# Expert results summed by the scatter into one DRAM row per token, in a hybrid decoder layer

## What was changed

The scatter adds to its destination instead of writing to it. There is one DRAM row per token, stored once from `X1` before the first scatter, and at the end one row per token is loaded instead of four. The pairwise sums on GpSimd and the three sums on VectorE per token tile are gone. The loads of the norm's scale and shift move from behind the first token tile's loads to behind the second's.

```diff
-        t[:, tt, :, 1] = tok[:, None] * TOPK + np.arange(TOPK)
+        t[:, tt, :, 1] = tok[:, None]
...
-        y_rows = nc.dram_tensor("y_rows", (SEQ * TOPK, D), F32, kind="Internal").ap()
+        total_rows = nc.dram_tensor("total_rows", (SEQ, D), F32, kind="Internal").ap()
...
             sp.dma_start(b_pg[1], b_ple_gate[:, 512:1024]).then_inc(ld_ple, 16)
+            for t in range(NT):
+                sp.wait_ge(ple_read, t + 1)
+                sp.dma_start(total_rows[t * P:(t + 1) * P, :], X1[:, t, :]).then_inc(st_total, 16)
...
             sp.wait_ge(y_sent, (n_extra + NE) * 16)
             for t in range(NT):
-                rows = y_rows[t * P * TOPK:(t + 1) * P * TOPK, :].rearrange("(p k) n -> p k n", k=TOPK)
-                for k in range(TOPK):
-                    if (t, k) == (3, 2):
-                        sp.wait_ge(ln_mv, NT + 1)
-                    sp.dma_start(y_in(t, k), rows[:, k, :]).then_inc(ld_y[t][k // 2], 16)
-                if t == 0:
+                sp.dma_start(X1[:, t, :], total_rows[t * P:(t + 1) * P, :]).then_inc(ld_total[t], 16)
+                if t == 1:
                     sp.dma_start(LN2[:, 0, :], ln2_g.partition_broadcast(P)).then_inc(ld_ln, 16)
                     sp.dma_start(LN2[:, 1, :], ln2_b.partition_broadcast(P)).then_inc(ld_ln, 16)
...
-            add_ple(0)
             for t in range(NT):
-                row = X1[:, t, :]
-                dve.wait_ge(ld_y[t][1], 32)
-                for k in (2, 3):
-                    link(V.tensor_tensor(row, row, y_in(t, k), ALU.add))
-                dve.wait_ge(fin_pair, t + 1)
-                link(V.tensor_tensor(row, row, y_in(t, 0), ALU.add))
-                if t:
-                    add_ple(t)
+                dve.wait_ge(ld_total[t], 16)
+                add_ple(t)
...
-                G.indirect_dma_start(y_rows, bass.IndirectOffsetOnAxis(d_idx[:, 0:1].bitcast(U32), 0), y_t, None,
-                                     bounds_check=SEQ * TOPK - 1, oob_is_err=False).then_inc(y_sent, 16)
+                G.indirect_dma_start(total_rows, bass.IndirectOffsetOnAxis(d_idx[:, 0:1].bitcast(U32), 0), y_t, None,
+                                     bounds_check=SEQ - 1, oob_is_err=False, compute_op=ALU.add
+                                     ).then_inc(y_sent, 16)
...
             gather(2, slots[:, 2, 0:1])
+            pool.wait_ge(st_total, 16 * NT)
...
-            def pair(t):
-                pool.wait_ge(ld_y[t][0], 32)
-                G.tensor_tensor(y_in(t, 0), y_in(t, 0), y_in(t, 1), ALU.add).then_inc(fin_pair, 1)
...
-            pair(0)
-            pair(1)
             for t in range(NT - 1):
                 shift(t)
-                if t + 2 < NT:
-                    pair(t + 2)
```

More of the change, by code:

```diff
@@ L176, in hybrid_layer @@
         LN2 = W[:, 8 * TW:9 * TW].rearrange("p (k n) -> p k n", k=2)
-        def y_in(t, k):
-            tile = ((0, 1), (2, 3), (9, 10), (11, 0))[t][k // 2]
-            return W[:, tile * TW + (k % 2) * D:tile * TW + (k % 2 + 1) * D]
         C = sb("C", [P, C_TOTAL])
@@ L256, in hybrid_layer @@
         ld_bias, ld_xslot, st_out = (sem(n) for n in ("ld_bias", "ld_xslot", "st_out"))
-        ld_y = [[sem(f"ld_y{t}_{pair}") for pair in range(2)] for t in range(NT)]
+        ld_total = [sem(f"ld_total{t}") for t in range(NT)]
+        st_total = sem("st_total")
         (split_done, x_hi, x_lo, wi_hi, wi_lo, proj_done, evac_done, conv_done, ba_split, ba_mm, ba_rows, ba_done, silu_done,
@@ L280, in hybrid_layer @@
          act_ready, at_mm, ah_ready, al_ready, y_evac, y_sent, dg_ready, gi_ready,
-         fin_pair, fin_rstd, fin_scaled, fin_times, fin_done, pool_steps) = (sem(n) for n in (
+         fin_rstd, fin_scaled, fin_times, fin_done, pool_steps) = (sem(n) for n in (
             "xg_zero gathered xgt_mm xh_ready xl_ready hi_ready lo_ready hi_used w_used h_read sig_ready "
             "act_ready at_mm ah_ready al_ready y_evac y_sent dg_ready gi_ready "
-            "fin_pair fin_rstd fin_scaled fin_times fin_done pool_steps").split())
+            "fin_rstd fin_scaled fin_times fin_done pool_steps").split())
         block = ctx.enter_context(nc.Block())
```

## The program it belongs to

```python
xt = x.reshape(t, d)                                  # t = 512 tokens, d = 1024
top_val, top_idx = lax.top_k(logits, 4)               # 4 of 32 experts per token
gates = softmax(top_val)
# each expert, in blocks of 128 rows gathered from xt:
hgu = xblk @ w_gate_up[e] + b_gate_up[e]
act = (clip(up) + 1.0) * (gate * sigmoid(1.702 * gate))
yb  = act @ w_down[e] + b_down[e]
y   = segment_sum(yb * buf_gate[:, None], buf_tok)    # sum of the 4 results of a token
...
ple = sigmoid(x @ w_ple_gate + b) * (p @ w_ple_proj)
x   = layer_norm(alpha * x + y + ple, ln2_g, ln2_b)
```

## The kernel as it stood

| | before |
|---|---|
| time, median of 3 runs | 1758.53 us (1757.94 to 1760.44) |
| the profiled execution: time, span | 1761.11 us, 1759.3 us |
| PE busy | 1660.3 us (94%) |
| DVE busy | 1337.6 us (76%) |
| ACT busy | 1020.8 us (58%) |
| POOL busy | 182.4 us (10%) |
| chain that ended last: PE, DVE, DMA | 86%, 5%, 2% |
| scatters `y_rows<-ET`: count, median from issue to landing | 32, 6.2 us |

### Profiler output for the unedited kernel

One profiled execution on the slowest core, in us unless ns is written; L12 is line 12 of the kernel. 1 busy time (PEld: TensorE's weight loads), 2 busy tenths in 40 slices (PEclk: granted clock), 3 DMA queues, 4 the chain that ended last, 5 costly groups with the idle time before them and its releaser, 6 DMA issues.

```text
span 1759.3 us, 21515 instructions
## 1 busy us (share of the span) xinstructions
PE 1660.3 (94%) x7508; PEld 1280.0 (73%) x7508; DVE 1337.6 (76%) x1021; ACT 1020.8 (58%) x831; POOL 182.4 (10%) x180
## 2 busy tenths in 40 slices
PE   5998977989898999999999999999999999999995
PEld 4775746974345788888888888888888888888862
DVE  5257634633335889999999999999999999999948
ACT  3234355021114677777777777777777777777733
POOL 0000102000030010111100100100010100111006
PEclk8999998999987899999999999999999999999998
DMA  7311013005406699999999999999999999999854
GB/s 239 100 51 46 1 73 119 0 1 203 182 3 260 256 370 376 359 362 376 372 363 377 356 375 371 365 360 364 366 376 374 362 371 369 363 379 369 320 186 187
DMA packets 105573, 470.55 MB, mean 267 GB/s; under 512 B 19634, under 2 KB 19762, under 8 KB 72340
## 3 DMA queue, kind: packets, MB, share of 16 engines
q1 hardware_dynamic: 95812, 453.28, 68.3%
q0 software_dynamic: 9728, 16.83, 2.6%
HBM read 463.34 MB, written 23.76 MB: 277 GB/s over the span
## 4 chain that ended last, share of the span: by engine, by line
PE 86%; DVE 5%; ACT 2%; DMA 2%; SPq 2%; issue 1%; POOL 1%; DVEq 0%; POOLq 0%; ACTq 0%
PE PS L811 27%; PE PS L816 13%; PE PS L829 13%; PE PS L837 6%; PE PS L479 5%; PE PS L703 3%; PE PS L796 3%; PE PS L477 3%; PE PS L806 2%; PE PS L505 1%; PE PS L618 1%; PE PS L608 1%; PE PS L619 1%; PE PS L487 1%; POOL dispatch_table L1726 1%
## 5 line engine op out<-in xcount | busy, mean ns | idle before, releaser
L1574 DVE TENSOR_TENSOR WR<-W,w_hi 128x2048 fp32r<-128x2048 f32 x383 | 865.5, 2289 | 89.6 <-ACT w_hi L1141 85.7
L1141 ACT ACTIVATE w_hi<-W 128x2048 fp32r<-128x2048 f32 x383 | 726.6, 1919 | 175.0 <-PE PS L811 149.4
L811 PE MATMUL PS<-w_hi,xh 128*128 128x512 f32 x1024 | 279.6, 395 | 0.0
L811 PE MATMUL PS<-w_hi,xl 128*128 128x512 f32 x1024 | 275.4, 391 | 0.0
L816 PE MATMUL PS<-WR,xh 128*128 128x512 f32 x1024 | 274.7, 390 | 0.0
L811 PEld LDWEIGHTS PS<-w_hi,xh 128*128 128x128 f32 x1024 | 190.7, 189 | 52.4 <-issue 14.4
L811 PEld LDWEIGHTS PS<-w_hi,xl 128*128 128x128 f32 x1024 | 193.3, 189 | 40.9
L816 PEld LDWEIGHTS PS<-WR,xh 128*128 128x128 f32 x1024 | 192.7, 188 | 40.8
L829 PE MATMUL PS<-w_hi,ah 128*128 128x512 f32 x512 | 161.7, 397 | 2.5 <-DVE al L1607 2.5
L829 PE MATMUL PS<-w_hi,al 128*128 128x512 f32 x512 | 158.9, 392 | 0.0
L837 PE MATMUL PS<-WR,ah 128*128 128x512 f32 x512 | 137.7, 391 | 0.0
(11 more groups left out here) (282 smaller groups left out, 1825.9 us busy)
## 6 DMA issues: line engine op xcount, KB each, us to landing
W<-in_w_gate_up_dram SPq DMA_DIRECT2D x256, 1024.0 KB, 6.4
W<-in_w_down_dram SPq DMA_DIRECT2D x128, 1024.0 KB, 6.9
W<-in_w_in_dram SPq DMA_DIRECT2D x6, 2048.0 KB, 9.2
W<-y_rows SPq DMA_DIRECT2D x16, 512.0 KB, 10.3
W<-in_w_out_dram SPq DMA_DIRECT2D x1, 4096.0 KB, 12.9
W<-in_w_ple_gate_dram SPq DMA_DIRECT2D x2, 2048.0 KB
XA<-in_xT_dram SPq DMA_DIRECT2D x4, 512.0 KB, 7.0
W<-in_w_in_dram SPq DMA_DIRECT2D x4, 512.0 KB, 7.8
```

The costliest lines, as they stand in the source:

```text
L811: last = mm(bank[n], x[:, k, :], w_hi[k % HI_SLOTS][:, n * 512:(n + 1) * 512], start=False, stop=False)
L1141: A(w_hi[k % HI_SLOTS][:, :], raws[k], ACT.Copy).then_inc(hi_ready, 1)
L1574: V.tensor_tensor(lows[k], raws[k], w_hi[k % HI_SLOTS][:, :].bitcast(F32), ALU.subtract).then_inc(lo_ready, 1)
```

## On the chip

Change in run time: -0.67%.

| | before | after |
|---|---|---|
| time, median | 1758.24 us (1756.98 to 1760.44, 4 runs) | 1746.71 us (1745.53 to 1747.62, 4 runs) |
| ratio | | 0.9933, 95% interval 0.9916 to 0.995 |
| profiled execution: span | 1759.3 us | 1744.0 us |
| last scaling of an expert's rows on ScalarE (start) to the end | 59.7 us | 48.7 us |
| first scatter to last scatter | 617.6 to 1701.6: 1084.0 us | 613.3 to 1697.2: 1083.9 us |

A forecast was written before the change was run, and what follows sets the result against it. TensorE was taken to bound the expert loop, and scatter, loads and VectorE's sums the end. With those sums gone VectorE would end at about 1746.2 instead of 1756.2 us, 10 us saved: 1748.5 us predicted, between 1745 and 1757.

The forecast's parts named there:

- The bound of each stretch: TensorE bounds the expert loop, busy 36.00 of 36 us, but not the end; after the change the tail follows TensorE.
- The size: Behind TensorE's last product: PLE product and sum 1.5 to 2.8 us, then norm 4.4 us; VectorE ends 10 us earlier.
- The cost of the addition: In the loop, 32 scatters also read destination rows, about 0.26 MB per expert beside 13 MB (2%), hidden by early weight loads.
- The rival: In the loop, adding scatters hold DMA engines longer, loads fall behind 1 us per expert, about 1775 us; slower by over 0.2%: 0.10.
- the slack: At the end, a last scatter 10 us slower would be absorbed: VectorE has some 4.5 us per tile and awaits TensorE's PLE.
- the partner: Behind the last scatter, VectorE's last sum took 3.26 us because GpSimd was adding at the same time.

## Review

### Why the prediction was right

**The main cause.** The gain is VectorE's three sums per token tile, which no longer stand between TensorE's last PLE product and the norm. Before, VectorE's chain took 10.8 us per tile against TensorE's 9.83, started late, and ended 16.6 us behind TensorE's last product (1739.66 to 1756.23). After, it ends 5.9 us behind TensorE's last product (1735.05 to 1740.99). With nothing but the sums left out of the kernel before, and all sixteen loads kept, the ratio was 0.9936, that of the change (0.9933) within the intervals, and the end behind the experts was 48.7 us long in both. What made the sums so dear was, for the most part, GpSimd's scale and shift at the same time: with these left out and all sums kept, 6.8 of the 11.0 us at the end came back, though a pair sum on GpSimd still stretched one sum from 1.24 to 3.25 us.

**The bound of each stretch was read rightly.** The prediction said that TensorE bounds the expert loop, that it doesn't bound the end, and that after the change it would. First to last scatter took 1084.0 us before and 1083.9 after, and the chain that ended last now runs over TensorE's PLE tiles.

**The size.** It forecast 10 us at the end, by 1.5 to 2.8 us of PLE product and sum plus 4.4 us of norm. Product and sum took 1.4 us (0.70 each), since GpSimd was through with its scale and shift before the last tile's sum (1735.54 against 1735.90), and the norm took the 4.4. VectorE's end came 10.6 us nearer to TensorE's last product; the rest of the 11.0 us lies in when TensorE began its PLE tiles and in the last store. That the short end of the 1.5 to 2.8 us came true was not foreseen. The predicted 1748.5 us stand against 1746.7.

**The cost of the addition.** It said that reads of 2% beside the weights would be hidden. They were: with the addition alone taken out of the changed kernel the ratio was 0.9936 against 0.9933. The 2% themselves were not measured, as the profile's count of bytes doesn't show these reads. The price exists, POOL 1.59 instead of 1.01 us and a last scatter of 6.05 instead of 3.21 us, but nothing on TensorE's path waits for it.

**The rival.** The adding scatter was to slow the loads by 1 us per expert. The slowest weight tile landed in 8.9 us instead of 8.0, and between 900 and 1650 us neither ScalarE nor VectorE once waited for a weight tile's landing.

**A step that missed: the slack.** The prediction said that even a last scatter 10 us slower would be absorbed, as VectorE has 4.5 us of work per tile. It counted VectorE alone. With half of TensorE's PLE work left out, the tiles were 7.0, 7.0 and 9.0 us apart, as each product waits for ScalarE's scaling, a table load and the sigmoid. From the first tile's product to VectorE's end this chain took 30.9 us (1712.15 to 1743.03), and in the changed kernel 34.5 us are between the same points (1706.51 to 1740.99). So some 3.6 us of further delay would be absorbed, not 10; this is an estimate from the two chains, and no run delayed the scatter. The changed kernel has it with a last scatter that is already 2.8 us slower. With the half of TensorE's work left out, the first product waited 4.2 us for the scatter and the load behind it, so there is little room.

**A detail that missed: the partner.** The prediction put the 3.26 us of the last tile's third sum on VectorE down to GpSimd, which "was adding at the same time". The lines show GpSimd at the norm's scale, a product, and then at its shift, both of the tile before. The first experiment on it took the adding for GpSimd's pair sums; leaving them out changed nothing (ratio 0.9999). With the scale and shift left out, the last two tiles' third sums took 1.24 us and the ratio was 0.9953. It made no difference to the forecast, as the change takes out the sums that were stretched.

### What to carry to other kernels

Sums over rows that a scatter has to write anyway can be left to the scatter, when each scatter is through before the next is sent and nothing else waits for its landing: here 32 adding scatters cost no time that could be told, and twelve VectorE and four GpSimd operations left a stretch where they counted. Price the end of a kernel by the period of each engine's chain per tile, with its waits on the other engines, and not by its work alone: the next limit here was 7.0 to 9.0 us per tile, right below TensorE's 9.83. When an operation is stretched, look in the timeline for what runs at that very time before naming the partner.

### What the runs showed of the hardware

A scatter of 128 rows of 4 KB, with those out of bounds left out, took POOL 1.59 us with an addition and 1.01 us without. The last one, with the DMA engines busy for 0.34 of its flight in all, took 6.05 us to be seen as done, against 3.2 us for the plain one; over all scatters, most of them beside the weight loads, the medians were 7.4 us, and 5.8 and 6.2 us in two kernels with the plain one.

Where both had two inputs in SBUF, VectorE and GpSimd took turns instead of sharing. Timeline of the kernel before, third tile:

```profile
1732.53 2.48 DVE L1663 TENSOR_TENSOR QK<-QK,W 128x1024 f32<-128x1024 f32 x2
...
1733.96 3.24 POOL L1794 TENSOR_TENSOR QK<-QK,W 128x1024 f32<-128x1024 f32 x1 [1.49 <-ACT QK L1202]
...
1735.04 3.25 DVE L1665 TENSOR_TENSOR QK<-QK,W 128x1024 f32<-128x1024 f32 x1
...
1737.29 3.22 POOL L1796 TENSOR_TENSOR QK<-QK,W 128x1024 f32<-128x1024 f32 x1
...
1738.33 0.69 DVE L1549 TENSOR_TENSOR ET<-ET,PS 128x512 f32<-128x512 f32 x1
...
1739.05 2.01 DVE L1655 TENSOR_TENSOR QK<-QK,ET 128x512 f32<-128x512 f32 x1
```

GpSimd's scale ended 2.19 us after VectorE's pair of sums had (1737.20 and 1735.01), about the 2.34 us that it takes alone, and VectorE's sum ended 1.09 us after GpSimd's scale had (1738.29 and 1737.20). The VectorE product at 1738.33, which reads one input from SBUF and one from PSUM, took its usual 0.69 us in the middle of GpSimd's shift; the sum at 1739.05, both inputs in SBUF, ended 0.55 us after that shift did. The Trainium skill, "SBUF — State Buffer", section "Who interferes with whom", says that a VectorE instruction with two SBUF inputs contends with a GpSimd instruction that reads SBUF, and that one with at most one SBUF input isn't touched, outside VectorE's 2-port modes. The same page of the Trainium skill, section "Summary: rules for kernel authors", says that the one issued second is blocked until the first is through. The trace agrees with both, with the numbers above.

ScalarE's table load took 1.28 us twice per tile, for the sigmoid and for the square root. The Trainium skill, "ScalarE: Activation LUTs", section "What ACT_TABLE_LOAD costs", gives about 1283 ns for the load itself and about 1380 ns of drain with it. The trace agrees on the load, and the drain isn't seen in it: with half of TensorE's PLE work left out, the scaling of the first tile ended at 1717.19, the load ran from 1717.21 to 1718.49, and the sigmoid began at 1718.50.
